# One-hots of the gate stage: four tokens compared at once, the gates applied by ScalarE

## The diff under test

VectorE compares `hot_i` of four tokens in one operation, without the gates. ScalarE then multiplies each token's 128 x 128 part in place by its gate, a scale for each partition, in the new function `weigh`, two banks ahead of the store. TensorE waits for `scaled` in place of `hot`.

```diff
                     nc.vector.tensor_tensor(hot_j[:, hb], iota[:].unsqueeze(1).broadcast_to([P, BT, P]),
                                             sel_t[:, 1, g * BT:(g + 1) * BT].unsqueeze(2).broadcast_to([P, BT, P]),
                                             ALU.is_equal)
-                    for j in range(BT):
-                        tok = slice(g * BT + j, g * BT + j + 1)
-                        ins = nc.vector.tensor_scalar(hot_i[:, hb, j, :], iota[:], sel_t[:, 0, tok], sel_t[:, 2, tok],
-                                                      ALU.is_equal, ALU.mult)
-                    ins.then_inc(hot, 1)
+                    nc.vector.tensor_tensor(hot_i[:, hb], iota[:].unsqueeze(1).broadcast_to([P, BT, P]),
+                                            sel_t[:, 0, g * BT:(g + 1) * BT].unsqueeze(2).broadcast_to([P, BT, P]),
+                                            ALU.is_equal).then_inc(hot, 1)
...
             for g in range(BANKS):
-                pe.wait_ge(hot, g + 1)
+                pe.wait_ge(scaled, g + 1)
...
         @block.scalar
         def _(act):
+            def weigh(g):
+                act.wait_ge(hot, g + 1)
+                for j in range(BT):
+                    one = hot_i[:, g % NHB, j, :]
+                    ins = nc.scalar.activation(one, one, ACT.Copy, scale=sel_t[:, 2, g * BT + j:g * BT + j + 1])
+                ins.then_inc(scaled, 1)
+
             for half in range(2):
                 up.high(act, 0, half)
+            for g in range(2):
+                weigh(g)
             for g in range(BANKS):
                 c, t0 = g // BC, g % BC * BT
+                if g + 2 < BANKS:
+                    weigh(g + 2)
```

More of the change, by code:

```diff
@@ L2064, in peer_gates @@
         pw = [ctx.enter_context(nc.psum_tensor(f"pg_pw{b}", [P, BT, P], F32)) for b in range(2)]
-        shaped, hot, made, stored = sem("shaped"), sem("hot"), sem("made"), sem("stored")
+        shaped, hot, scaled, made, stored = sem("shaped"), sem("hot"), sem("scaled"), sem("made"), sem("stored")
         wrote = [sem(f"wrote{b}") for b in range(2)]
```

## What the kernel has to compute

```python
def block(args):
    xk, ik, gk = args
    act = jax.nn.gelu(jnp.einsum('tkd,td->tk', expert_u[ik], xk))
    return jnp.einsum('tk,tkd->td', gk * act, expert_v[ik])
```

## Where the time went without the edit

| what | value |
|---|---|
| time, median of 3 runs | 3733.06 us (3728.74 to 3734.59) |
| profiled execution | 3725.33 us, span 3723.1 us |
| TensorE (PE) busy | 3291.8 us, 88% |
| VectorE (DVE) busy | 2581.7 us, 69% |
| ScalarE (ACT) busy | 905.4 us, 24% |
| GpSimd (POOL) busy | 800.5 us, 22% |

### Its profile

How to read it: one execution, slowest core, us unless ns; L and a number is a source line. 1 busy time by engine, 2 the same in 40 slices (tenths; PEclk the granted TensorE clock), 3 DMA queues, 4 the chain that set the end, 5 groups by cost and what they waited for, 6 DMA issues and landing times. The chain is left out here.

```text
span 3723.1 us, 45198 instructions
## 1 busy us (share of the span) xinstructions
PE 3291.8 (88%) x17345; PEld 2827.4 (76%) x17345; DVE 2581.7 (69%) x5414; ACT 905.4 (24%) x1300; POOL 800.5 (22%) x628
## 2 busy tenths in 40 slices
PE   7995714697899999999899999996899999999997
PEld 5453503543899999999899999996688888888885
DVE  2005535412213999999788888885798998988986
ACT  2002000103111222222344444443222222222222
POOL 0000010000000011101233333332244443443441
PEclk9996656797899999999999999998899999999999
DMA  2100011032111444444588898987888888888884
GB/s 92 46 0 12 2 17 15 14 113 83 52 40 51 134 142 145 141 145 145 194 298 321 295 322 293 330 284 301 304 294 308 295 300 301 296 309 291 302 301 146
DMA packets 335022, 695.52 MB, mean 187 GB/s; under 512 B 40517, under 2 KB 192905, under 8 KB 328649
## 3 DMA queue, kind: packets, MB, share of 16 engines
q1 hardware_dynamic: 250664, 386.30, 30.0%
q0 software_dynamic: 84144, 306.35, 24.3%
HBM read 580.12 MB, written 110.64 MB: 186 GB/s over the span
## 5 line engine op out<-in xcount | busy, mean ns | idle before, releaser
L1748 POOL DMA_INDIRECT dr_row<-in_peer_v_dram,idx x288 | 425.5, 1477 | 664.8 <-DVE acc_s L1767 654.0
L1748 POOL DMA_INDIRECT gr_row<-in_peer_u_dram,idx x240 | 290.3, 1210 | 465.6 <-DVE raw L1757 443.4
L1767 DVE SCALAR_TENSOR_TENSOR acc_s<-dr_row,gate,acc_s 128x1024 f32<-128x1024 f32 x288 | 367.3, 1275 | 0.0
L2280 DVE TENSOR_TENSOR acc<-pd_po,acc 128x512 f32<-128x512 f32 x384 | 264.2, 688 | 120.5 <-PE pd_po L2313 120.5
L1757 DVE CUSTOM_DVE_ANT_0 gr_row<-gr_row,xs 128x1024 f32<-128x1024 f32 x240 | 288.4, 1216 | 0.0
L2166 ACT ACTIVATE pg_wb<-pg_pw 128x512 f32<-128x512 f32 x192 | 210.7, 1098 | 56.1 <-PE pg_pw L2144 56.0
L2123 DVE TENSOR_SCALAR pg_hot_i<-pg_iota,sel_t 128x128 f32<-128x128 f32 x768 | 212.9, 355 | 0.0
L2144 PE MATMUL pg_pw<-pg_hot_i,pg_hot_j 128*128 128x128 f32 x1536 | 203.3, 276 | 3.0 <-DVE pg_hot_i L2123 3.0
L2144 PEld LDWEIGHTS pg_pw<-pg_hot_i,pg_hot_j 128*128 128x128 f32 x1536 | 194.8, 192 | 3.4 <-DVE pg_hot_i L2123 3.4
L1748 POOL DMA_INDIRECT tr_row<-in_peer_u_dram,idx x48 | 57.7, 1203 | 534.5 <-DVE raw L1757 457.4
L1726 ACT ACTIVATE ta_a<-ta_pa 128x384 f32<-128x384 f32 x128 | 62.9, 492 | 433.5 <-PE ta_pa L1711 433.5
(11 more groups left out here) (496 smaller groups left out, 8140.8 us busy)
## 6 DMA issues: line engine op xcount, KB each, us to landing
pd_v<-in_peer_v_dram SPq DMA_DIRECT2D x128, 512.0 KB, 4.3
w_d<-pg_wb SPq DMA_DIRECT2D x48, 1024.0 KB, 10.3
pd_w<-w_d SPq DMA_DIRECT2D x64, 768.0 KB, 6.5
pd_a<-act_d SPq DMA_DIRECT2D x64, 768.0 KB, 8.1
ta_u<-in_peer_u_dram SPq DMA_DIRECT2D x64, 512.0 KB, 3.7
ga_u<-in_peer_u_dram SPq DMA_DIRECT2D x64, 512.0 KB, 6.5
act_d<-ta_a SPq DMA_DIRECT2D x128, 192.0 KB, 1.9
act_d<-ga_a SPq DMA_DIRECT2D x128, 192.0 KB, 4.3
```

The lines of the kernel that those rows point to most:

```text
L1748: pool.indirect_dma_start(self.buf[i % self.n][:], None, self.table, bass.IndirectOffsetOnAxis(ap=self.idx[:, col:col + 1], axis=0)).then_ ...
L1767: self.nc.vector.scalar_tensor_tensor(out=out, in0=self.buf[i % self.n][:], scalar=w[:, col:col + 1], in1=out, op0=ALU.mult, op1=ALU.add). ...
L2280: nc.vector.tensor_tensor(out, po[(OUTS * g + o) % NPO][:], out, ALU.add).then_inc(o_added, 1)
```

## Expected

TensorE was taken to bound the gate stage; the loop's 11.95 us against 11.87 added 5 us over 64 blocks, partly hidden by slack, plus a few us for first weighing and later loads: 3738 us from 3733, range 3727 to 3760.

## On the chip

The edit cost 0.74% of the run time.

The changed kernel takes 3757.51 us, the median of five runs (3753.12 to 3764.39), against 3733.06 us, the median of five runs beside them: 1.0074 times the time before, 95% interval 1.0056 to 1.0092, so 24.5 us slower. The prediction had 3738 us, range 3727 to 3760, and gave "slower" 0.43.

A forecast was written before the change was run, and what follows sets the result against it.

The forecast's parts named there:

- slower: Whole kernel: the outcome that the change makes it slower, chance 0.43.
- the length of the loop: Gate stage, ScalarE and VectorE waiting on each other: 12.2 us, 11.1 with three products, mean 11.95 against TensorE's 11.87.
- nothing VectorE is spared can shorten the stage: Gate stage: TensorE busy 760 of 765 us, so VectorE's saving of 82 us lies off the path.
- The price of the passes: ScalarE's four scaled 128x128 passes a bank: 0.3 us each, 1.2 us a bank, 230 us in all.
- The slack of 2 to 3 us: Gate stage: TensorE's slack before it needs "low", some 2 to 3 us, hides part of the loop's 5 us.
- VectorE's idle time ahead of low: Gate stage before the change: VectorE idles 1.12 us before each "low" subtraction, on ScalarE's "high" copy.
- later loads of the expert rows: Gate stage: later expert-row loads, together with the first bank's weighing, add a few us.
- the first bank's weighing: Gate stage: weighing the first bank, together with later loads of the expert rows, adds a few us.
- Within 0.2%: Whole kernel: the outcome that the time stays within 0.2% of the time before, chance 0.5.
- the upper end: Gate stage: if passes take 0.4 us, the loop is 12.35 us and the kernel ends near 3763 us.

## Looking back

### Why the prediction came out wrong

**The cause.** For each block of 128 experts ScalarE copies the high parts of the transposed weights, and VectorE then makes the low parts by subtracting this copy; TensorE needs both. The change made ScalarE wait for VectorE's newest one-hots ahead of copying the high parts, while VectorE makes the next one-hots only after the low parts that need this copy. This loop takes 12.08 us a block on average, TensorE's own work 11.87 us; and the lag that grows from it makes the loads of expert rows late. With the high copies put ahead of the weighing, and no other difference, the kernel took 3728.8 us against 3732.4 us for the kernel before and 3757.5 us for the change. The prediction named this loop, and it is there; two sizes in it failed, the length of the loop and, above all, what late loads add.

**That nothing VectorE is spared can shorten the stage: right but for a quarter of a per cent.** With the one compare alone, and the gates not applied at all, the kernel took 3725.8 us against 3732.4 us, 0.24% less (interval 0.13 to 0.35%), though 80 us of VectorE's work had gone. TensorE was busy for 760 of 765 us of this stage before.

**The price of the passes: right.** 0.3 us each was forecast; four take 1.17 us from the first start to the store that follows (2220.49 to 2221.66 us), 0.29 us each, though the profile shows 391 ns for one. The Trainium skill, "VectorE: DVE Perf Modes", section "The TRN2 errata — SBUF-src ops pay a fixed extra latency per instruction", gives ScalarE from SBUF to SBUF 224 cycles and one for each element at 1.2 GHz, so 293 ns for 128 elements as an estimate; the distance between starts agrees with it. And with the high copies ahead of the weighing and four idle passes of the same size put before them, which wait for no one-hots, the kernel took 3737.5 us against 3733.2 us for the kernel before.

**The length of the loop: too short.** The prediction took VectorE's whole list of a block and put one weighing, one store and one copy behind it: 11.1 us with three row products, 12.2 with four, 11.95 on average (its own terms give 11.93, so under 4 us over 64 blocks and not 5). But from the first one-hots after low ScalarE has three weighings, three stores, two gelus and the copy to do, 7.6 us without a gap, and that is longer than what VectorE has left in most blocks. The loop takes the longer way at each step: 11.30 us in the block with three row products, 12.45 where two come right after low, 12.33 and 12.22 in the others; only the 12.22 is the predicted length. The Trainium skill, "PSUM — Partial Sum Buffer", section "Engine vs sequencer instructions", says that the queues of ScalarE and VectorE are strictly first in, first out; this case's timeline agrees, the operations in it stand in the program's order. The excess over TensorE is 0.21 us a block and not 0.08, so 13 us and not 5. The slack of 2 to 3 us that was to hide a part is borne out: with the loads of expert rows sent early, TensorE begins to wait once low stands some 4.0 us behind the transposes and not 1.7. (VectorE's idle time ahead of low, which the prediction read as 1.12 us in each block, was 2.3 to 2.7 us in the blocks with three row products; nothing in its sum hangs on this.)

**How it reaches TensorE: the term that was mis-sized most.** The prediction put "later loads of the expert rows" at a few us, together with the first bank's weighing (TensorE waited 3.9 us for the first one-hots and not 3.0), and expected TensorE to meet the loop at the low parts. Instead ScalarE's lag made its gelu late, and SyncE's queue stood behind the store of its result. At the end of a chunk the next load of expert rows then left 0.6 to 1.8 us behind the transposes and not 0.2, and 2.5 to 3.5 us behind two writes of 1 MB and not 5.1. TensorE waited for such loads 23.5 us after the first block, against 3.5 us before, and four of the waits were followed by a slower clock that cost 7.4 us more. With the loads sent two blocks ahead and the loop left as it was, the kernel took 3739.9 us: 18 of the 24.5 us went away with the late loads, and 7 us stayed. The prediction had 5 us for everything.

**The likeliest outcome and the range.** "Within 0.2%" had the highest chance because both terms were taken as small. The measured time lies in the range, near its end, but for another reason than the one that the upper end stood for (passes of 0.4 us): that it lies inside is luck.

### What to carry to other kernels

When work moves to an engine with time to spare, write down for each wait in its list what the other engine needs of it before it can produce the next one. If that closes a loop, add up both engines' lists step by step, taking the later of the two at each, and compare with the period of the engine that bounds. That ScalarE was busy for only 324 of 765 us said nothing about it, and neither do mutual waits: with the copies put first, VectorE and ScalarE still waited 182 and 99 us for each other and the kernel lost nothing. Here it was enough to put the operation that others wait for ahead of the one that waits for the newest data. And follow a lag further than to the next consumer: a queue that issues stores and loads in one order passes it on to the loads.

### What was not expected of the hardware

The loads of 512 KB that TensorE waited for all left a few microseconds behind two writes of 1 MB, and took about twice the usual time to land, at a DMA share of about 1.0 (1.00 to 1.04 where it was read). The median of such loads in this stage of the kernel before was 6.6 us. Those waited for took 12.0 to 13.9 us before, 5.1 us behind the writes; 12.2 to 14.7 us in the changed kernel, 2.5 to 3.5 us behind them; and 13.4 to 14.6 us when the load was issued ahead of the activations' store, about 1 us behind the writes. In the changed kernel the first six of these took at most 12.9 us and the last five at least 13.7, at the same distance from the writes; why is not known.

Waits of TensorE of 2.9 to 3.3 us were each followed by some 1.85 us lost to a lower granted clock (0.58 to 0.63 in the 4 us after them), and a wait of 2.61 us by 0.25 us only, with the granted clock at 1.00.

What VectorE's saving alone gained, 6.5 us or 0.24%, is more than the 2.4 us that the stage became shorter in the profiled runs; where the rest comes from was not tried.
